# Experts as one pipeline over blocks, rows gathered directly, modulation in three parts

## The diff under test

The modulation is made in three parts of 2048 columns, in the setup, in the first norm and in the stage of the gate projection. The router makes row numbers for each block by one-hot products and stores the token rows in order; the first expert's chunks are requested during the norm and the routing, two of them into a part of the residual that is saved and brought back. The experts are one loop over blocks: the parts of the eight up chunks are made for the next block and those of the four down chunks for the present one, each time anew, also where the expert stays the same. There is one raw buffer per chunk. Rows are gathered and results scattered by index in the loop, and the combine loads them in order. Memory for the sorted rows is no longer cleared.

```diff
+def ada_part(K, st, g):
+    A, name, NR, NW, R = K.A, f"ada{g}", 4, 512, 2 if g == 0 else 1
...
+    def tensor(pe):
+        for k in range(KT):
+            pe.wait_ge(s_w[k % NR], 16 * (k // NR + 1))
+            for j in range(4):
+                mm = pe.matmul(pm[at(j), :], K.csil[:, k, 0:R], w[k % NR][:, j, :], start=k == 0, stop=k == KT - 1)
+            mm.then_inc(s_mm, 1)
...
 def stage_route(K):
+                for k in range(KT):
+                    for h in range(2):
+                        mm = pe.matmul(pl2[h][tok(h), :], rw[:, k, :], K.hN[:, k, h * BANK:(h + 1) * BANK], start=k == 0, stop=k == KT - 1)
...
+                for u in range(NU):
...
+                    mm = pe.matmul(pv, low[:, u, :], high[:, u, :], start=u == 0, stop=u == NU - 1)
...
 def stage_experts(K):
             def _(sp):
+                with sp.Fori(0, NE - 1) as e:
+                    end = sp.value_load(K.blk_at[0:1, bass.ds(e + 1, 1)], min_val=1, max_val=NBLK)
+                    for c in range(NCHUNK):
+                        sp.wait_ge(s_wl[c], end)
+                        request_expert(K, sp, c, e + 1, s_raw[c])
...
             def _(pool):
+                with pool.Fori(0, n) as b:
+                    pool.wait_ge(s_t, b + 2)
+                    pool.tensor_copy(cx[:], K.moe_xi[:, bass.ds(b + 2, 1)]).then_inc(s_at, 1)
...
+                    gather(cx[:])
...
+                    pool.indirect_dma_start(yb, bass.IndirectOffsetOnAxis(ap=cy[:], axis=0), y[:], None,
+                                            bounds_check=2 * T - 1, oob_is_err=False).then_inc(s_st, 16)
...
             def _(pe):
+                def up(b, n):
+                    cols = lambda w, c: w[:, c, :].rearrange("p (a f) -> p a f", a=2)[:, :, half(n)]
+                    for c in UP:
+                        if n == 0:
+                            pe.wait_ge(s_wl[c], b + 1)
+                        mm = matmul3(pe, pu[:, n, :, :], (xh[:, c, :], xl[:, c, :]), (cols(wh, c), cols(wl, c)), start=c == 0, stop=c == KT - 1)
+                        if n == 1:
+                            mm.then_inc(s_used, 1)
...
+                with pe.Fori(0, count(pe)) as b:
+                    pe.wait_ge(s_xl, b * 2 + 2)
+                    up(b, 0)
+                    up(b, 1)
+                    turn_h(b, 0)
+                    turn(b + 1)
+                    turn_h(b, 1)
+                    pe.wait_ge(s_ye, b + 1)
+                    for c in DOWN:
...
             def _(act):
+                def cast_up(b, e, cs):
+                    for c in cs:
+                        act.wait_ge(s_raw[c], e * 16 + 16)
+                        act.wait_ge(s_used, b * KT + (c + 1))
+                        cast(c)
...
+                with act.Fori(0, n) as b:
+                    this, after = expert(act, b), expert(act, b + 1)
+                    copy_out(b)
+                    for c in DOWN:
+                        act.wait_ge(s_raw[c], this * 16 + 16)
+                        cast(c)
+                    silu(b, 0)
+                    cast_up(b, after, UP[0:5])
+                    silu(b, 1)
+                    for n_ in U:
+                        act.wait_ge(s_ht, b * 2 + (n_ + 1))
+                        act.activation(hh[:, ke[n_], :].bitcast(F32R), ph_of(n_), ACT.Copy).then_inc(s_hh, 1)
+                    turned(b + 1)
+                    cast_up(b, after, UP[5:])
...
             def _(dve):
+                with dve.Fori(0, count(dve)) as b:
+                    for c in DOWN:
+                        dve.wait_ge(s_wh, b * NCHUNK + (c + 1))
+                        rest(c)
+                    gated(b, 0)
+                    rest_up(b, UP[0:3])
+                    gated(b, 1)
+                    for n in U:
+                        dve.wait_ge(s_hh, b * 2 + (n + 1))
+                        dve.tensor_tensor(hl[:, ke[n], :].bitcast(F32R), ph_of(n), hh[:, ke[n], :], ALU.subtract).then_inc(s_hl, 1)
+                    turned(b + 1)
+                    rest_up(b, UP[3:])
...
 def stage_combine(K, gcol):
+                    for k in (1, 0):
+                        sp.dma_start(a[k][i % NB][:], yb[k * T + i * P:k * T + (i + 1) * P, :]).then_inc(s_g[k][i % NB], 16)
```

More of the change, by code:

```diff
@@ L162, in flat_rows, with sync, vector @@
     return ap.rearrange("(r w) -> r w", w=w)
+def ada_part(K, st, g):
+    A, name, NR, NW, R = K.A, f"ada{g}", 4, 512, 2 if g == 0 else 1
+    w = [K.sb(f"{name}_w{i}", [P, 4, NW], stack=st) for i in range(NR)]
+    bias, out = K.sb(f"{name}_bias", [P, NW], stack=st), K.sb(f"{name}_out", [P, NW], stack=st)
+    pm, pt = K.ps(f"{name}_sum", [P, NW], st), K.ps(f"{name}_turn", [P, 4, BANK], st)
+    s_w = [K.sem(f"{name}_w{i}") for i in range(NR)]
+    s_bias, s_mm, s_all, s_ev, s_t, s_col = (K.sem(f"{name}_{x}") for x in ("bias", "mm", "sums", "biased", "turned", "cols"))
+    at = lambda j: slice(32 * j, 32 * j + R)
+    def sync(sp):
+        for k in range(KT):
+            if k >= NR:
+                sp.wait_ge(s_mm, k - NR + 1)
+            sp.dma_start(w[k % NR][:], A["ada_w"][0, k * P:(k + 1) * P, g * 2048:(g + 1) * 2048].rearrange("p (j n) -> p j n", j=4)) \
+                .then_inc(s_w[k % NR], 16)
+        for j in range(4):
+            for r in range(R):
+                c = g * 2048 + j * NW
+                sp.dma_start(bias[32 * j + r:32 * j + r + 1, :], A["ada_b"][:, c:c + NW]).then_inc(s_bias, 16)
+    def tensor(pe):
+        for k in range(KT):
+            pe.wait_ge(s_w[k % NR], 16 * (k // NR + 1))
+            for j in range(4):
+                mm = pe.matmul(pm[at(j), :], K.csil[:, k, 0:R], w[k % NR][:, j, :], start=k == 0, stop=k == KT - 1)
+            mm.then_inc(s_mm, 1)
+        pe.wait_ge(s_ev, 4)
+        for j in range(4):
+            for i in range(4):
+                mm = pe.matmul(pt[:, j, i * R:(i + 1) * R], out[at(j), i * P:(i + 1) * P], K.c("ident")[at(j), at(j)], start=True, stop=True)
+        mm.then_inc(s_t, 1)
+    def vector(dve):
+        dve.wait_ge(s_bias, 16 * 4 * R)
+        dve.wait_ge(s_mm, KT)
+        for j in range(4):
+            dve.tensor_tensor(out[at(j), :], pm[at(j), :], bias[at(j), :], ALU.add).then_inc(s_ev, 1)
+        dve.wait_ge(s_t, 1)
+        for r in range(R):
+            c = 48 if r else 16 * g
+            t = pt[:, :, 0:4 * R].rearrange("p j (i r) -> p j i r", r=R)[:, :, :, r]
+            dve.tensor_copy(K.modcols[:, c:c + 16].rearrange("p (j i) -> p j i", j=4), t).then_inc(s_col, 1)
+        dve.wait_ge(s_col, R)
+        for o in ((8, 56), (), (32,))[g]:
+            dve.tensor_scalar(K.modcols[:, o:o + 8], K.modcols[:, o:o + 8], 1.0, None, ALU.add)
+    return sync, tensor, vector
@@ L177, in stage_setup @@
         at += n
-    mod = K.dram("mod", [2, 6 * D])
     with K.stage() as st:
         rows = [K.sb(f"vec_rows{i}", [P, P], stack=st) for i in range(ntile)]
-        mrows = K.sb("mod_rows", [64, P], stack=st)
         crow = K.sb("cond_rows", [16, P], stack=st)
[L183 to L187, removed]
-        pt = K.ps("vec_ps", [P, ntile * P], st)
[L189 to L193, removed]
+        ada_sync, ada_tensor, ada_vector = ada_part(K, st, 0)
+        pt = K.ps("vec_ps", [P, ntile * P], st)
+        s_const, s_rows, s_cond, s_t, s_tc, s_zero, s_sil = (
+            K.sem(f"setup_{x}") for x in ("const", "rows", "cond", "turned", "copied", "zero", "silu"))
         pieces = []
@@ L205, in _ @@
             def _(sp):
-                sp.dma_start(K.const[:], K.const_dram).then_inc(s_const, 16)
                 sp.dma_start(crow[0:8, :], flat_rows(A["c"], P)).then_inc(s_cond, 16)
                 sp.dma_start(crow[8:16, :], flat_rows(A["c_ctx"], P)).then_inc(s_cond, 16)
[L209 to L220, removed]
+                sp.dma_start(K.const[:], K.const_dram).then_inc(s_const, 16)
+                ada_sync(sp)
             @block.gpsimd
@@ L241, in _ @@
                 pe.wait_ge(s_sil, 1)
[L242 to L248, removed]
+                ada_tensor(pe)
                 pe.wait_ge(s_rows, 16 * len(pieces))
@@ L252, in _ @@
                 mm.then_inc(s_t, 1)
-                pe.wait_ge(s_tc, 1)
-                pe.wait_ge(s_modrows, 32)
-                pe.transpose(pt[:, 0:64], mrows[:], K.c("ident")[0:64, 0:64]).then_inc(s_t, 1)
             @block.vector
             def _(dve):
[L259 to L263, removed]
+                ada_vector(dve)
                 dve.wait_ge(s_t, 2)
                 dve.tensor_copy(K.cols[:], pt[:]).then_inc(s_tc, 1)
[L266 to L271, removed]
 def stage_turn_in(K):
@@ L327, in matmul3, with stage_norm @@
     return pe.matmul(out, r(w[1]), r(x[0]), start=False, stop=stop)
-def stage_norm(K, name, src, dst, ntok, gain, shift=None, scale=None):
+def stage_norm(K, name, src, dst, ntok, gain, shift=None, scale=None, ada=None, requests=None):
     W = min(512, ntok)
@@ L348, in stage_norm, with _ @@
         to = lambda h, k: tmp[k % NB][:] if parts else at(dst, h, k)
```

(206 more changed lines are left out.)

188 lines of the change are left out of this document (101 added, 87 removed).

## The computation

```python
mod_x = (silu(c) @ ada_w + ada_b)            # 6 x 1024 columns: shift, scale, gate, twice
mod_c = (silu(c_ctx) @ ada_w + ada_b)        # used: its first shift and scale
x = x + g1x * mixer_output(...)
x = x + g2x * hier_moe(modulate(rmsnorm(x, norm2_g), sh2x, sc2x), ...)

def hier_moe(h, ...):                        # top-1 of 4 groups, then top-2 of its 8 experts
    ...
    dest = pad_start[sorted_e] + arange(n_assign) - start[sorted_e]   # blocks of 128 rows
    buf = zeros(n_blocks * 128, d).at[dest].set(tok[token_of])
    def expert_block(xb, e):
        gate, up = split(xb @ e_w_in[e], 2)  # 1024 -> 2 x 512
        return (silu(gate) * up) @ e_w_out[e]                         # 512 -> 1024
    y = yb[dest] * weights
    return segment_sum(y, token_of)
```

## Where the time went without the edit

| what | value |
|---|---|
| median of three runs | 4253.8 us |
| profiled execution, its span | 4255.09 us, 4253.6 us |
| TensorE busy | 3437.3 us (81%) |
| VectorE busy | 2085.9 us (49%) |
| ScalarE busy | 1205.5 us (28%) |
| last vector step of the setup stage | starts at 108.78 us |
| route stage, first weight request | 1173.22 us |
| expert stage, first and last start of a down or up product | 1268.4 to 2073.9 us |
| first gather of the combine | 2087.06 us |

### Profiler output for the unedited kernel

The page is one execution under the profiler, slowest core; times in us unless marked ns, Lnnn a source line. Parts: engine busy times, 40 slices in busy tenths (PEclk is TensorE's granted clock), DMA queues, the critical chain, the costliest instruction groups (busy, mean ns, idle before and its releaser), DMA issues. The chain is left out here.

```text
span 4253.6 us, 52248 instructions
## 1 busy us (share of the span) xinstructions
PE 3437.3 (81%) x18817; PEld 2720.4 (64%) x18818; DVE 2085.9 (49%) x2963; ACT 1205.5 (28%) x1836; POOL 181.6 (4%) x258
## 2 busy tenths in 40 slices
PE   8499994775858898888559986876767998998977
PEld 1388773663646777667438876754645887787855
DVE  0411462445227655777541117547534775676543
ACT  0401121334216554766331004242212110111021
POOL 1000000131010000000100000000000000000000
PEclk9799996788959999999779998997978999999988
DMA  7232350384649766999513321110021322232211
GB/s 257 70 92 86 119 167 20 96 236 154 224 150 328 279 231 229 335 329 334 198 37 98 99 73 64 58 39 15 3 89 38 92 88 89 85 93 84 84 53 46
DMA packets 398414, 558.84 MB, mean 131 GB/s; under 512 B 43293, under 2 KB 283604, under 8 KB 398164
## 3 DMA queue, kind: packets, MB, share of 16 engines
q1 hardware_dynamic: 348136, 425.17, 31.0%
q10 hardware_dynamic: 33056, 72.89, 4.8%
q0 software_dynamic: 17104, 59.17, 3.6%
HBM read 448.36 MB, written 108.79 MB: 131 GB/s over the span
## 5 line engine op out<-in xcount | busy, mean ns | idle before, releaser
L1830 DVE TENSOR_TENSOR exp_w_lo<-exp_w_raw,exp_w_hi 128x1024 fp32r<-128x1024 f32 x384 | 450.4, 1221 | 144.7 <-ACT exp_w_hi L1804 142.3
L1804 ACT ACTIVATE exp_w_hi<-exp_w_raw 128x1024 fp32r<-128x1024 f32 x384 | 382.1, 1051 | 175.3 <-DMA exp_w_raw<-in_expert_w_in 149.0
L325 PE MATMUL in_ps_psum<-hN_hi,in_wh 128*128 128x512 f32 x704 | 276.5, 393 | 41.2 <-DVE in_wl L319 41.2
L325 PE MATMUL up_ps_psum<-hN_hi,up_wh 128*128 128x512 f32 x704 | 281.3, 400 | 30.6 <-DVE up_wl L319 30.6
L326 PE MATMUL up_ps_psum<-hN_lo,up_wh 128*128 128x512 f32 x704 | 280.9, 399 | 0.0
L327 PE MATMUL up_ps_psum<-hN_hi,up_wl 128*128 128x512 f32 x704 | 280.7, 399 | 0.0
L326 PE MATMUL in_ps_psum<-hN_lo,in_wh 128*128 128x512 f32 x704 | 275.9, 392 | 0.0
L327 PE MATMUL in_ps_psum<-hN_hi,in_wl 128*128 128x512 f32 x704 | 275.5, 391 | 0.0
L325 PE MATMUL exp_up_psum<-exp_w_hi,exp_x_hi 128*128 128x512 f32 x592 | 236.1, 399 | 11.7 <-DVE exp_w_lo L1830 11.2
L317 DVE CAST in_wh<-in_w 128x1024 fp32r<-128x1024 f32 x44 | 30.6, 695 | 427.6 <-PE in_ps_psum L327 414.9
L326 PE MATMUL exp_up_psum<-exp_w_lo,exp_x_hi 128*128 128x512 f32 x592 | 231.4, 391 | 0.0
(11 more groups left out here) (604 smaller groups left out, 7541.0 us busy)
## 6 DMA issues: line engine op xcount, KB each, us to landing
exp_w_raw<-in_expert_w_in SPq DMA_DIRECT2D x256, 512.0 KB, 5.3
exp_w_raw<-in_expert_w_out SPq DMA_DIRECT2D x128, 512.0 KB, 6.1
up_w<-in_ffn_up SPq DMA_DIRECT2D x88, 512.0 KB
moe_rows<-zero_rows ACTq DMA_DIRECT2D x50, 512.0 KB, 2.7
ada_w<-in_ada_w SPq DMA_DIRECT2D x12, 2048.0 KB, 8.2
in_w<-in_w_in SPq DMA_DIRECT2D x44, 512.0 KB, 4.3
down_w<-in_ffn_down SPq DMA_DIRECT2D x44, 512.0 KB
exp_rows<-moe_rows POOLq DMA_DIRECT2D x39, 512.0 KB, 7.6
```

Source lines behind the costliest of these rows:

```text
L325: pe.matmul(out, r(w[0]), r(x[0]), start=start, stop=False)
L1804: act.activation(wh[:, c, :].bitcast(F32R), raw[r][:], ACT.Copy).then_inc(s_wh, 1)
L1830: dve.tensor_tensor(wl[:, c, :].bitcast(F32R), raw[r][:], wh[:, c, :], ALU.subtract).then_inc(s_wl[r], 1)
```

## Expected

Transfers were taken to bound the kernel in the expert stage where each expert has one block. Gains of 72 + 6 + 32 + 24 + 4 + 28 = 166 us gave 4088 us, range 4020 to 4150.

## Timing with the edit

Run time went down by 5.6%.

The kernel takes 4016.1 us (median of four runs, 4008.29 to 4025.65) against 4255.1 us before: a ratio of 0.944, with a 95% interval of 0.9414 to 0.9465, or 239 us less. The profiled execution took 4010.64 us, its span 4008.8 us. The forecast was 4088 us in a range of 4020 to 4150, so the time fell just under the range, and the gain was 239 us instead of 166.

The account below looks back on a forecast made before the run.

Parts of the forecast that it names:

- the rate of the transfers as a ceiling: Expert stage: 6.3 MB of weights an expert at 329 GB/s, 20 us with rows; stage 735 us, gain 72 us.
- The bound of a block: Expert stage: transfers, 20 us, bound an expert's one block; VectorE's work, 19 us with waits, each further block.
- VectorE's 14.7 us of subtractions: Each of 37 expert blocks: twelve chunks at 1.221 us; about 2.8 us for smaller groups makes 17.5 us.
- Remaking the parts in every block: Expert stage: splitting twelve chunks per block instead of per expert costs VectorE 17.5 us a block, 19 us with waits.
- The idle transfers in experts of several blocks: Expert stage: transfers idle during an expert's second block, as raw chunks stay until its last; 5 x 19 us.
- Modulation: Setup: 55 us and a 9 us round trip leave; 8 return in first norm, 28 in gate projection; net 28 us.
- routing: Before the experts: logits gain near 18 us, scattered stores' 20 us go, new work costs about 12; net 32 us.
- clearing: Clearing rows, no longer done: a gain of 4 us.
- the combine: After the experts: 6.3 us steps held by gathers become VectorE's 3.5 us with direct loads; a gain of 24 us.
- the earlier chunks: Start of the expert stage: the first chunks are already in place, a gain of about 6 us.
- The way to the other side: Expert stage: a ring of waits stretches blocks to 25 us, stage 925 us, kernel about 4280 us; chance of slower 0.03.

## Looking back

### Why the prediction was right in direction and too small

The main cause of the gain is the expert stage, and in it the raw buffers. With twelve raw weight buffers alone in the old kernel the time fell from 4254.6 to 4154.5 us, 100 of the 239 us; blocks went from 22.0 to 19.1 us. The up products in two halves gave 39 us more: with them put back into one pass the new kernel took 4055.5 instead of 4016.1 us, and a block 19.0 instead of 17.9 us. The rest is mainly setup, modulation, routing and the combine.

- **The step that failed: the rate of the transfers as a ceiling.** The prediction read a DMA share of 0.93 at 329 GB/s as a limit, charged 20 us to each expert with one block and 19 us to each further block, and so 735 us to the stage, a gain of 72 us. That transfers held the old blocks was right: with only a quarter of each weight chunk loaded the old kernel took 4169.3 us, at 19.1 us a block. But it was the single set of eight buffers that held their rate: chunks 4 to 7 could be asked for only after chunks 0 to 3 had been cast and subtracted. With twelve buffers the old kernel moved 380 GB/s, the new one 366, and with the unused rows of each block moved in and out as well 410, still at 17.9 us a block. From its first to its last product the stage went from 805.5 to 667.2 us, 138 us instead of 72: this term alone missed by 66 us, where the whole forecast missed by 72. The Trainium skill's page "DMA: Bandwidth & Descriptors", section "Bandwidth", has 425 GB/s for a 16 MB load on a core whose neighbour is idle; the 410 GB/s here, of loads, row reads and stores together, lie just below it.
- **The bound of a block was named wrongly.** VectorE's 14.7 us of subtractions were right (12 x 1.218 us), but its whole work comes to 92% of 17.9 us, 16.5 us, and not 19 with waits. TensorE, which the prediction did not price, sets the block: busy 100 of 100 us at a granted clock of 1.00. It could have been priced from the trace before: the 72 products of a block start 0.227 us apart where nothing waits, which is 16.3 us, and the short turning products come on top. Before, it was busy 88% in the stage, with the clock at about 0.96: behind a wait of 2.25 and 0.65 us the clock stood at 0.50, the 1.2 GHz level, for about 3 us. With twelve buffers in the old kernel the clock was 1.00 and one wait of about 0.7 us a block stayed.
- **Remaking the parts in every block cost nothing, and brought little by itself.** The prediction charged it as 17.5 us of VectorE's time in every block. With the up products in one pass, the new kernel needs 19.0 us a block, the old one with twelve buffers 19.1. The extra remaking in the five surplus blocks hides behind TensorE. The idle transfers in experts of several blocks, which the prediction charged with 19 us each, are there (213 GB/s in one stretch) and cost nothing above 17.9.
- **Modulation was mis-sized too.** The forecast was 28 us net: 64 out of setup, 8 and 28 given back in the first norm and the gate projection. Measured were 68 out of setup, 2 given back by the start of the gate projection's stage, and 21 in that stage, so 45 us net by the first scan product. The forecast took 0.43 us for each of the 64 passes of a part as in the old setup, 27 us; now the passes of a part keep TensorE busy for 10 to 15 us, and TensorE waits for the columns ahead of most groups of eight passes, so the transfers set their pace. How much of the miss this explains was not tried.
- **Near the forecast: routing, clearing and the combine.** Forecast were 42 us up to the first expert product, with 4 for the clearing and 6 for the earlier chunks; measured were 39 us (from a lead of 45.4 to one of 84.7 us). The logits went from 27.5 to 10.0 us; the other parts of this sum were not measured one by one. The combine's steps went from 6.3 to 3.3 us, VectorE's 1.28 + 2.15, forecast as 3.5; its products spread over 23.4 instead of 45.5 us, 22 us against 24 forecast.
- **The way to the other side** was a ring of waits through the single set of raw chunks and the interleaved order. It would have taken 25 us a block. It does not appear: every block is at 17.9 us. Waits that depend on each other in that way were in the kernel before, through its eight buffers.

What stays open: the run with twelve buffers also changed the order in which the chunks are requested, and no run keeps the two apart. The eight buffers were not tried in the new loop, where parts remade in each block need all chunks of an expert at hand.

### What to carry to other kernels

A DMA share near 0.9 does not say that the rate beside it is the most there is. That requests wait for buffers does not settle it either: between requests the queue waited for VectorE's subtractions in the old kernel (271 of 390 us), with twelve buffers (183 of 280 us) and after the change (199 of 340 us). What changed was that ScalarE no longer waited for landings (83.6 us in those 390 us before, none with twelve buffers), and only the run with more buffers told buffers from bytes. Price every engine's work in a block, also the one that seems to have idle time, since that is the floor when the waits go. A bound read from one rate should be tried with more buffers before the schedule around it is rewritten: here the buffers, in the old schedule, gave 90 of the 133.5 us between the first and the last up product.

### What the hardware showed that was not expected

- Modulation products with one or two output rows, written to partitions 0, 32, 64 and 96, ran side by side. At a granted clock of 1.00, 32 passes that waited for nothing took 3.62 us, so four took about the 0.43 us that one pass to a single place took in the old setup at the same clock. The Trainium skill's page "TensorE: Matmul & The Clock Gate", section "Part 3: Packing small matmuls — row/col tiling", says that such products run concurrently when each output starts in its own strip of 32 partitions; the trace agrees, with a factor of nearly 4 here. At a granted clock of 0.50 eight such passes took 1.89 us (at 95 us); the setup's groups of eight took as long, where the profile reports 1.00, and why stays open.

```profile
609.85 3.62 PE L191 MATMUL ada_sum_psum<-ada_w,cond_silu 128*1 128x512 f32 x32
```

- The DMA share went from 0.97 at 366 GB/s to 1.03 at 410 with no other change than more rows. It is the share of time in which packets are under way, and the same share can stand beside different rates: 0.94 stood beside 327 GB/s in one 100 us stretch of the old expert stage and beside 359 in one of the new.
- A stretch of about 3.7 us in which TensorE did only 0.77 us of work was followed by about 3 us at a granted clock of 0.50; waits of about 0.7 us in each block left the clock at 1.00.
